# A decoder layer's attention heads: the first two row blocks of scores in one visit, and the hand-written queue orders that go with it

## Chip, cores and metric

The kernel runs on one core of a Trainium2 chip. The metric is the device time of one execution in microseconds, the median of several runs. The times before: 620.55 us, from 620.36 to 621.0 in three runs. TensorE is called PE below, VectorE DVE, ScalarE ACT and SyncE SP.

## What is computed

One decoder layer for 512 tokens of width 1024, in float32. A normed input goes through one input projection whose columns belong to two groups of heads; both norm and rotate their queries and keys.

```
h = rms_norm(x, attn_norm);  q, k, v per head = h @ w_in;  q, k = rope(rms_norm(q)), rope(rms_norm(k))
MoBA heads (8, width 64):  p = softmax(causal(q k^T / 8));  o = p v        (two key blocks of 256: all past blocks are kept)
diff heads (4, two maps):  p = softmax(map 0) - lam * softmax(map 1);  o = rms_norm(p v) * (1 - lam_init)
x = x + concat(o) @ w_out;  x = x + (silu(h2 @ w_gate) * (h2 @ w_up)) @ w_down,  h2 = rms_norm(x)
```

## The kernel before

**Stages.** The input is transposed and split in a high and a low part; then come eight head pairs, the output projection and the FFN. A pair is two MoBA heads (pairs 0 to 3) or one diff head with its two maps (pairs 4 to 7). Pairs 1 to 3 are one hardware loop on each engine, pairs 5 and 6 another; 0, 4 and 7 are written out.

**Fill.** While a pair's attention runs, PE also computes the projections of the next pair: `fill(n)` issues n of its 24 products. A product is three matmuls of 512 columns (lines 1483 to 1485): high by high, high by low and low by high parts. In pair 7 the fill is part of the output projection. All other PE work of a pair (scores, transposes, outputs) is plain f32.

**Attention of one pair.** The 512 queries are four row blocks of 128; block qt has keys 0 to 128(qt + 1). For each block: PE's `scores` (line 1547) writes two score rows, one for each head or map, to banks 2 and 3. DVE's `maxima` adds the causal mask on the diagonal (1021), reduces to the maxima (1024) and makes the bias (1027). ACT's `exps` (622) writes the probabilities and their sums to one of two buffers, block qt to buffer qt % 2. DVE's `norm` inverts the sums and scales the probabilities (1037 to 1046). PE's `turn_p` (1560) transposes them, ACT's `pt_copy` (632) copies the transposes to SBUF, and `heads_out` (1577, 1585) multiplies by the values. All blocks use the same two banks, so `scores` of a block wait until the exponentials of the block before have read them:

```
if from_(t, 1) or qt >= 1:
    pe.wait_ge(ex_s, t * 8 + 2 * qt)
```

**The next pair's queries and keys.** ACT's `q_evac` and `k_evac` read the projection and write its squares. SP's `rotate` (444) moves the halves of each head, four DMAs for each, behind the evacuation, and SP's weight loads (436) stand in the same queue. PE's `mean_squares` (1515) sums the squares, DVE's `scales` makes the reciprocal roots (921 to 979) and `q_rope` and `k_rope` rotate (984 to 988). PE's `spread_k` (1523) turns the key scales, and DVE's `k_norm` (1012) makes the keys that the next `scores` wait for. `project_hi` on ACT (549) and `project_lo` on DVE (946) split each weight tile; `turn_v` (1532) and `v_scale` (1004) turn the values.

**Diff heads.** The head output has a norm of its own: ACT's `o_squares` (642), DVE's `o_norm` (921 to 939, 1057), PE's `turn_o` (1594), then `mix_hi` on ACT (652) and `mix_lo` on DVE (1066). All are done in the pair after. MoBA heads have only `mix_hi` (649) and `mix_lo` (1063).

**Order.** Nothing schedules at run time. Every engine takes its instructions in the order in which the code lists them, and each waits on semaphores. DVE's order of a pair in the diff loop is

```
maxima 0, norm 0, maxima 1, v_scale, project_lo 2, norm 1, maxima 2, o_norm (pair before), maxima 3,
norm 2, norm 3, mix_lo (pair before), project_lo 3, q_rope, scales, k_rope, k_norm, project_lo 4
```

## Time and profile before

| | before |
|---|---|
| time, median of 3 runs | 620.55 us (620.36 to 621.0) |
| the profiled execution | 619.64 us |
| its span, first to last instruction | 617.8 us |
| granted TensorE clock, mean | 1.00 |
| busy share of the span: PE, DVE, ACT | 97%, 77%, 50% |

A busy share is an average over the span. Where one engine is nearly always busy, the gaps in its own list, and what ended each of them, say more than the shares of the others. A duration is that of one record; records of matmuls overlap, so the time that one takes from the engine is read from start to start.

### The profile page before, as it was taken

The numbers are of one execution on the slowest core, as the hardware profiler recorded it, in microseconds if no ns is written. First come the engines' busy times: TensorE is split into PE (matmuls) and PEld (weight loads), VectorE is DVE, ScalarE is ACT, GpSimd is POOL, SyncE is SP. The second block draws the span as 40 slices with busy tenths as digits, with TensorE's granted clock in tenths as the row PEclk, the third lists the DMA queues.
The fourth block names the chain that finished last, engine by engine and source line by source line (L and its number), as shares of the span: only waits on it lengthen the run. The fifth ranks groups of instructions, "written<-read, shape, count | busy, mean of one in ns | idle before, by whom it ended". The sixth has DMA issues, their size and how long they took to land.

```text
span 617.8 us, 10356 instructions
## 1 busy us (share of the span) xinstructions
PE 600.6 (97%) x3774; PEld 515.6 (83%) x3774; DVE 477.9 (77%) x787; ACT 311.6 (50%) x533; POOL 28.1 (5%) x28
## 2 busy tenths in 40 slices
PE   5999999999999899999999999999999999999997
PEld 5867677776778586879999999999999998888886
DVE  3867777687687788688878787788778877999774
ACT  5445546364545454444653645445443655555551
POOL 0000000000000000000000000000000012145200
PEclk9999999999999999999999999999999999999999
DMA  8324040322314052513413322244114459699901
GB/s 302 96 71 129 1 136 17 119 59 77 94 43 137 0 170 68 171 36 124 150 35 137 137 81 87 108 137 137 69 69 137 137 129 263 193 192 205 195 36 68
DMA packets 32953, 70.31 MB, mean 114 GB/s; under 512 B 3344, under 2 KB 3728, under 8 KB 32912
## 3 DMA queue, kind: packets, MB, share of 16 engines
q1 hardware_dynamic: 26896, 58.22, 28.1%
q0 software_dynamic: 6016, 11.54, 10.6%
q8 instruction: 27, 0.44, 0.3%
q14 instruction: 14, 0.11, 0.1%
HBM read 63.45 MB, written 2.10 MB: 106 GB/s over the span
## 4 chain that ended last, share of the span: by engine, by line
PE 89%; DVE 6%; ACT 2%; issue 2%; DMA 1%; DVEq 0%; SPq 0%; ACTq 0%
PE ps L1483 26%; PE ps L1484 25%; PE ps L1485 25%; PE ps L1547 3%; PE ps L1560 2%; PE ps L1515 2%; PE ps L1577 1%; PE ps L1624 1%; DVE w_lo L964 1%; ACT probs L622 1%; DVE w_lo L946 1%; PE ps L1585 1%; PE ps L1806 1%; DMA ident<-ident 1%; DVE residual L1215 0%
## 5 line engine op out<-in xcount | busy, mean ns | idle before, releaser
L1483 PE MATMUL ps<-h_sum_parts,w_hi 128*128 128x256 f32 x432 | 120.6, 279 | 0.7 <-ACT q_kept L806 0.7
L1484 PE MATMUL ps<-h_sum_parts,w_hi 128*128 128x256 f32 x432 | 120.9, 280 | 0.0
L1485 PE MATMUL ps<-h_sum_parts,w_lo 128*128 128x256 f32 x432 | 120.5, 279 | 0.0
L1483 PE MATMUL ps<-h_parts,w_hi 128*128 128x512 f32 x192 | 81.3, 423 | 2.6 <-DVE h_parts L1081 2.2
L1483 PEld LDWEIGHTS ps<-h_sum_parts,w_hi 128*128 128x128 f32 x432 | 81.2, 188 | 0.9 <-ACT q_kept L806 0.9
L1484 PEld LDWEIGHTS ps<-h_sum_parts,w_hi 128*128 128x128 f32 x432 | 81.1, 188 | 0.0
L1485 PEld LDWEIGHTS ps<-h_sum_parts,w_lo 128*128 128x128 f32 x432 | 80.8, 187 | 0.0
L1485 PE MATMUL ps<-h_parts,w_lo 128*128 128x512 f32 x192 | 75.4, 393 | 0.0
L1484 PE MATMUL ps<-h_parts,w_hi 128*128 128x512 f32 x192 | 75.1, 391 | 0.0
L622 ACT ACTIVATE probs<-ps,small 128x128 f32<-128x128 f32 (+3 forms) x64 | 39.0, 614 | 51.0 <-DVE small L1027 51.0
L1484 PE MATMUL ps<-w_lo,hidden_parts 128*128 128x512 f32 x154 | 59.9, 389 | 0.0
L1483 PE MATMUL ps<-w_hi,hidden_parts 128*128 128x512 f32 x154 | 59.9, 389 | 0.0
L1485 PE MATMUL ps<-w_hi,hidden_parts 128*128 128x512 f32 x154 | 59.9, 389 | 0.0
L1483 PE MATMUL ps<-h_first_parts,w_hi 128*128 128x256 f32 x192 | 53.7, 280 | 0.0
L1484 PE MATMUL ps<-h_first_parts,w_hi 128*128 128x256 f32 x192 | 53.7, 280 | 0.0
L1485 PE MATMUL ps<-h_first_parts,w_lo 128*128 128x256 f32 x192 | 53.6, 279 | 0.0
L1483 PEld LDWEIGHTS ps<-h_parts,w_hi 128*128 128x128 f32 x192 | 36.2, 189 | 19.7 <-issue 13.6
L964 DVE TENSOR_TENSOR w_lo<-w_raw,w_hi 128x1024 fp32r<-128x1024 f32 x29 | 35.3, 1222 | 16.4 <-ACT w_hi L584 16.4
L1485 PEld LDWEIGHTS ps<-h_parts,w_lo 128*128 128x128 f32 x192 | 36.0, 188 | 8.2
L964 DVE TENSOR_TENSOR w_lo<-w_raw_odd,w_hi 128x1024 fp32r<-128x1024 f32 x25 | 30.5, 1222 | 13.2 <-ACT w_hi L584 13.2
L1484 PEld LDWEIGHTS ps<-h_parts,w_hi 128*128 128x128 f32 x192 | 36.3, 189 | 5.3
L529 POOL DMA_DIRECT2D w_raw_odd<-wt x12 | 14.6, 1214 | 539.8 <-DVE w_lo L1323 539.8
(179 smaller groups left out, 1243.4 us busy)
## 6 DMA issues: line engine op xcount, KB each, us to landing
w_raw<-wt SPq DMA_DIRECT2D x61, 512.0 KB, 4.3
w_raw_odd<-wt SPq DMA_DIRECT2D x24, 512.0 KB, 4.1
w_raw_odd<-wt POOLq DMA_DIRECT2D x12, 512.0 KB, 7.6
down_raw<-wt SPq DMA_DIRECT2D x6, 512.0 KB, 9.2
w_raw<-wt POOLq DMA_DIRECT2D x5, 512.0 KB, 10.0
residual<-x SPq DMA_DIRECT2D x4, 512.0 KB, 5.5
q_rotated<-q_gained SPq DMA_DIRECT2D x32, 64.0 KB, 2.0
k_rotated<-k_gained SPq DMA_DIRECT2D x32, 64.0 KB, 2.0
```

The source lines that it names most:

```text
L529: pool.dma_start(down_raw("B11", c).rearrange("p (f n) -> p f n", n=SEQ), down_rows(role, c), accum_op=ALU.add).then_inc(tb_added[c], 16)
L622: nc.scalar.activation(PR[qt % 2][:, a, 0:W], ps[:, 2 + a, 0:W], ACT.Exp, bias=NB[:, i:i + 1], scale=RQ[:, i:i + 1], accum_out=SUM[:, i:i ...
L946: nc.vector.tensor_tensor(WL[:, slot], RAW[:, slot], WH[:, slot].bitcast(F32), ALU.subtract).then_inc(w_lo, 1)
L964: nc.vector.tensor_tensor(WL[:, n % SLOTS], product_source(n), WH[:, n % SLOTS].bitcast(F32), ALU.subtract).then_inc(c_lo, 1)
L1483: nc.tensor.matmul(dst, lh, rh, start=start, stop=False, skip_group_check=True)
L1484: nc.tensor.matmul(dst, lh, rl, start=False, stop=False, skip_group_check=True)
L1485: return nc.tensor.matmul(dst, ll, rh, start=False, stop=stop, skip_group_check=True)
L1515: ins = nc.tensor.matmul(ps[:, 7, c:c + 2], SQ[:, tt * P:(tt + 1) * P], IND, start=True, stop=True, skip_group_check=True)
L1547: ins = nc.tensor.matmul(ps[:, 2 + a, 0:W], QF[rows[a], qs], KF[rows[a], 0:W], start=True, stop=True, skip_group_check=True)
L1560: ins = nc.tensor.transpose(ps[:, bank, kt * P:(kt + 1) * P], PR[qt % 2][:, a, kt * P:(kt + 1) * P], ident[:])
L1577: ins = nc.tensor.matmul(ps[rows, 6, qs], VF[:, kt, rows], PT[:, a, kt, qs], start=kt == 0, stop=kt == TT - 1, skip_group_check=True)
L1585: ins = nc.tensor.matmul(ps[:, 6, qs], PT[:, 0, kt, qs], VF[:, kt], start=kt == 0, stop=kt == qt, skip_group_check=True)
```

## The change

The four visits of a pair (one for each block) become three: blocks 0 and 1, block 2, block 3. The scores of block 0 go to columns 256 to 384 of their banks and those of block 1 to 0 to 256, so that both diagonals lie side by side at columns 128 to 384. One mask addition and one bias serve both, with a reduction for each; one reciprocal serves both in `norm`. In the MoBA pairs the transposes of block 0 go to columns 384 to 512 of the bank that takes those of block 1, and both are copied once block 1's are there.

The orders of PE, DVE and ACT are written anew for three visits. Shown are the functions and the two loops; pairs 0, 4 and 7 follow the same pattern. Some places in it: `o_norm` stands ahead of `maxima` of the second visit and `mix_lo` ahead of that of the third; `k_rope` stands ahead of `scales`, and `project_lo(., 4)` ahead of `k_norm`; `pt_copy` of block 2 stands ahead of the last exponentials. On PE, the fills in the MoBA loop all stand ahead of `heads_out`, where one stood between its two parts; between the last scores and the last transposes are now one product, the transposes of block 2 and four products. In pair 7 `turn_v` comes after the first scores and four products, where it came first.

```diff
+VISITS = ((0, 1), (2,), (3,))
+NV = len(VISITS)
+def score_at(qt):
+    return 2 * P if qt == 0 else 0
...
+        def turned_at(qt, moba):
+            return 3 * P if moba and qt == 0 else 0
...
-            def exps(t, qt, moba):
-                W = (qt + 1) * P
-                act.wait_ge(nb_s, t * 4 + (qt + 1))
-                for a in range(2):
-                    i = 2 * qt + a
...
+            def exps(t, v, moba):
+                act.wait_ge(nb_s, t * NV + (v + 1))
+                for qt in VISITS[v]:
+                    W = (qt + 1) * P
+                    at = score_at(qt)
+                    for a in range(2):
+                        i = 2 * qt + a
...
             def pt_copy(t, qt, moba):
                 for a in maps(moba):
-                    act.wait_ge(pt_s, turned(t, qt, a, moba))
+                    act.wait_ge(pt_s, turned(t, max(qt, 1) if moba else qt, a, moba))
...
             with act.Fori(1, MOBA_PAIRS) as t:
+                project_hi(t + 1, 2)
                 exps(t, 0, True)
+                q_evac(t + 1, False)
+                exps(t, 1, True)
                 pt_copy(t, 0, True)
-                exps(t, 1, True)
-                project_hi(t + 1, 2)
+                pt_copy(t, 1, True)
                 project_hi(t + 1, 3)
+                pt_copy(t, 2, True)
                 exps(t, 2, True)
-                pt_copy(t, 1, True)
-                q_evac(t + 1, False)
-                exps(t, 3, True)
                 k_evac(t + 1, False)
-                pt_copy(t, 2, True)
                 pt_copy(t, 3, True)
                 project_hi(t + 1, 4)
                 v_evac(t + 1)
...
             with act.Fori(MOBA_PAIRS + 1, PAIRS - 1) as t:
                 project_hi(t + 1, 2)
                 exps(t, 0, False)
+                o_squares(t - 1)
+                q_evac(t + 1, True)
+                exps(t, 1, False)
                 pt_copy(t, 0, False)
-                exps(t, 1, False)
-                o_squares(t - 1)
+                pt_copy(t, 1, False)
+                mix_hi(t - 1, False)
+                project_hi(t + 1, 3)
+                pt_copy(t, 2, False)
                 exps(t, 2, False)
-                project_hi(t + 1, 3)
-                q_evac(t + 1, True)
-                pt_copy(t, 1, False)
-                exps(t, 3, False)
                 k_evac(t + 1, True)
-                pt_copy(t, 2, False)
-                mix_hi(t - 1, False)
                 pt_copy(t, 3, False)
                 project_hi(t + 1, 4)
                 v_evac(t + 1)
...
+            def maxima(t, v):
+                n = t * NV + (v + 1)
+                first, blocks = VISITS[v][0], len(VISITS[v])
+                i = slice(2 * first, 2 * (first + blocks))
+                at = P if v == 0 else first * P
+                diagonal = ps[:, 2:4, at:at + blocks * P].rearrange("p a (b k) -> p a b k", b=blocks)
                 dve.wait_ge(sc_s, n)
-                nc.vector.tensor_tensor(diagonal, diagonal, mask[:].unsqueeze(1).broadcast_to([P, 2, P]),
+                nc.vector.tensor_tensor(diagonal, diagonal,
+                                        mask[:].unsqueeze(1).unsqueeze(1).broadcast_to([P, 2, blocks, P]),
                                         ALU.add).then_inc(masked, 1)
                 dve.wait_ge(masked, n)
-                nc.vector.tensor_reduce(MX[:, i], ps[:, 2:4, 0:W], AX.X, ALU.max).then_inc(mx_s, 1)
+                for qt in VISITS[v]:
+                    s0 = score_at(qt)
+                    ins = nc.vector.tensor_reduce(MX[:, 2 * qt:2 * qt + 2], ps[:, 2:4, s0:s0 + (qt + 1) * P], AX.X,
+                                                  ALU.max)
+                ins.then_inc(mx_s, 1)
...
+            def norm(t, v, moba):
+                first, blocks = VISITS[v][0], len(VISITS[v])
+                i, last = 2 * first, 2 * (first + blocks)
+                dve.wait_ge(ex_s, t * 8 + last)
+                nc.vector.reciprocal(RS[:, i:last], SUM[:, i:last]).then_inc(rs_s, 1)
...
             with dve.Fori(1, MOBA_PAIRS) as t:
                 maxima(t, 0)
+                project_lo(t + 1, 2)
+                v_scale(t)
                 norm(t, 0, True)
                 maxima(t, 1)
-                v_scale(t)
                 norm(t, 1, True)
                 maxima(t, 2)
-                project_lo(t + 1, 2)
+                project_lo(t + 1, 3)
                 norm(t, 2, True)
-                maxima(t, 3)
-                project_lo(t + 1, 3)
-                norm(t, 3, True)
                 q_rope(t + 1)
+                k_rope(t + 1)
                 scales(t + 1)
-                k_rope(t + 1)
+                project_lo(t + 1, 4)
                 k_norm(t + 1)
-                project_lo(t + 1, 4)
                 mix_lo(t, True)
...
             with dve.Fori(MOBA_PAIRS + 1, PAIRS - 1) as t:
                 maxima(t, 0)
+                project_lo(t + 1, 2)
+                v_scale(t)
                 norm(t, 0, False)
+                o_norm(t - 1)
                 maxima(t, 1)
-                v_scale(t)
-                project_lo(t + 1, 2)
                 norm(t, 1, False)
+                mix_lo(t - 1, False)
                 maxima(t, 2)
-                o_norm(t - 1)
-                maxima(t, 3)
+                project_lo(t + 1, 3)
                 norm(t, 2, False)
-                norm(t, 3, False)
-                mix_lo(t - 1, False)
-                project_lo(t + 1, 3)
                 q_rope(t + 1)
+                k_rope(t + 1)
                 scales(t + 1)
-                k_rope(t + 1)
+                project_lo(t + 1, 4)
                 k_norm(t + 1)
-                project_lo(t + 1, 4)
...
-            def scores(t, qt):
+            def scores(t, v):
+                first = VISITS[v][0]
...
-                if from_(t, 1) or qt >= 1:
-                    pe.wait_ge(ex_s, t * 8 + 2 * qt)
+                if from_(t, 1) or v >= 1:
+                    pe.wait_ge(ex_s, t * 8 + 2 * first)
                 rows = (slice(0, HEAD), slice(HEAD, P))
-                for a in range(2):
-                    ins = nc.tensor.matmul(ps[:, 2 + a, 0:W], QF[rows[a], qs], KF[rows[a], 0:W], start=True,
-                                           stop=True, skip_group_check=True)
+                for qt in VISITS[v]:
+                    W = (qt + 1) * P
+                    at = score_at(qt)
+                    for a in range(2):
+                        ins = nc.tensor.matmul(ps[:, 2 + a, at:at + W], QF[rows[a], qt * P:W], KF[rows[a], 0:W],
+                                               start=True, stop=True, skip_group_check=True)
...
             with pe.Fori(1, MOBA_PAIRS) as t:
                 fill = filler(t + 1)
                 fill(1)
                 scores(t, 0)
+                fill(3)
+                turn_v(t)
+                fill(4)
+                scores(t, 1)
+                fill(1)
+                turn_p(t, 0, True)
+                turn_p(t, 1, True)
+                fill(3)
+                scores(t, 2)
+                fill(1)
+                turn_p(t, 2, True)
+                fill(4)
+                turn_p(t, 3, True)
                 fill(2)
-                turn_v(t)
-                fill(1)
-                scores(t, 1)
-                turn_p(t, 0, True)
-                fill(4)
-                scores(t, 2)
-                fill(4)
-                turn_p(t, 1, True)
-                scores(t, 3)
-                fill(6)
-                turn_p(t, 2, True)
                 mean_squares(t + 1)
-                turn_p(t, 3, True)
                 fill(5)
                 heads_out(t, 0, True)
                 spread_k(t + 1)
-                fill(1)
                 heads_out(t, 1, True)
...
             with pe.Fori(MOBA_PAIRS + 1, PAIRS - 1) as t:
                 fill = filler(t + 1)
                 fill(1)
                 scores(t, 0)
+                fill(3)
+                turn_v(t)
+                fill(4)
+                scores(t, 1)
                 fill(1)
-                turn_v(t)
+                turn_p(t, 0, False)
+                turn_p(t, 1, False)
+                fill(2)
+                turn_o(t - 1)
                 fill(1)
-                scores(t, 1)
-                turn_p(t, 0, False)
+                scores(t, 2)
+                fill(1)
+                turn_p(t, 2, False)
                 fill(4)
-                scores(t, 2)
-                fill(4)
-                turn_p(t, 1, False)
-                fill(1)
-                scores(t, 3)
-                fill(1)
-                turn_o(t - 1)
-                fill(5)
-                turn_p(t, 2, False)
-                fill(1)
+                turn_p(t, 3, False)
+                fill(2)
                 mean_squares(t + 1)
-                turn_p(t, 3, False)
                 fill(5)
                 heads_out(t, 0, False)
                 spread_k(t + 1)
                 heads_out(t, 1, False)
```

## Rows read from the trace of the kernel before

**Rows 1.** Part 1 of the page: busy time of each engine, share of the span, instructions

```profile
PE 600.6 (97%) x3774; PEld 515.6 (83%) x3774; DVE 477.9 (77%) x787; ACT 311.6 (50%) x533; POOL 28.1 (5%) x28
```

**Rows 2.** The list of PE's waits: total us, times, longest us

```profile
PE ps L1547 <- ACT probs L622: 2.1, 5, 0.6
PE ps L1547 <- DVE k_ready L1012: 1.6, 2, 0.9
PE ps L1532 <- DVE k_ready L1012: 1.3, 1, 1.3
...
PE ps L1560 <- DVE probs L1046: 0.4, 2, 0.2
```

**Rows 3.** The timeline of PE in pair 5: start us, duration us, instruction

```profile
181.29 0.92 PE L1547 MATMUL ps<-k_ready,q_ready 64*128 64x384 f32 x4
...
186.01 1.13 PE L1547 MATMUL ps<-k_ready,q_ready 64*128 64x512 f32 x4
187.07 0.50 PE L1483 MATMUL ps<-h_parts,w_hi 128*128 128x512 f32 x1
...
187.87 0.60 PE L1594 MATMUL ps<-ident,o_normed 128*128 128x128 f32 x4
188.23 0.48 PE L1483 MATMUL ps<-h_parts,w_hi 128*128 128x512 f32 x1
...
191.75 0.49 PE L1560 MATMUL ps<-ident,probs 128*128 128x128 f32 x3
...
201.02 0.48 PE L1483 MATMUL ps<-h_parts,w_hi 128*128 128x512 f32 x1
...
202.68 0.49 PE L1547 MATMUL ps<-k_ready,q_ready 64*128 64x128 f32 x4 [0.72 <-DVE k_ready L1012]
```

**Rows 4.** The timeline of DVE in pair 5

```profile
178.58 0.69 DVE L1024 TENSOR_REDUCE small<-ps 128x2 f32<-128x512 f32 x1
...
179.99 1.22 DVE L946 TENSOR_TENSOR w_lo<-w_raw,w_hi 128x1024 fp32r<-128x1024 f32 x1
...
183.88 0.16 DVE L921 SCALAR_TENSOR_TENSOR small<-small 128x4 f32<-128x4 f32 x1
...
185.66 0.69 DVE L1057 TENSOR_TENSOR o_normed<-ps,small 128x512 f32<-128x512 f32 x1
187.19 0.43 DVE L1021 TENSOR_TENSOR ps<-ps,mask 128x256 f32<-128x256 f32 x1 [0.83 <-PE ps L1547]
...
191.23 0.75 DVE L1046 SCALAR_TENSOR_TENSOR probs<-probs,small 128x512 f32<-128x512 f32 x1
...
193.62 0.75 DVE L1066 SCALAR_TENSOR_TENSOR mixed_parts<-ps,small,mixed_parts 128x512 f32 x1 [1.57 <-ACT mixed_parts L652]
```

**Rows 5.** The timeline of ACT in pair 5

```profile
176.77 0.45 ACT L622 ACTIVATE probs<-ps,small 128x128 f32<-128x128 f32 x1
...
180.13 0.56 ACT L622 ACTIVATE probs<-ps,small 128x256 f32<-128x256 f32 x1
...
181.59 0.23 ACT L642 ACTIVATION_READ_ACCUMULATOR q_squared<-ps 128x1 f32 x1
...
185.13 0.19 ACT L622 ACTIVATION_READ_ACCUMULATOR probs<-ps,small 128x1 f32 x1
...
187.22 0.39 ACT L632 ACTIVATE probsT<-ps 128x256 f32<-128x256 f32 x1
...
192.66 0.68 ACT L652 ACTIVATE mixed_parts<-ps,small 128x512 f32 x1
```

**Rows 6.** The timeline of PE in pair 2

```profile
103.06 1.13 PE L1547 MATMUL ps<-k_ready,q_ready 64*128 64x512 f32 x4
```

**Rows 7.** The timeline of DVE in pair 2

```profile
108.42 0.48 DVE L1041 TENSOR_SCALAR probs<-probs,small 128x512 f32<-128x512 f32 x1
```

**Rows 8.** The timeline of SP's DMA issues in pair 5

```profile
191.84 2.41 SPq L444 DMA_DIRECT2D k_rotated<-k_gained  x4
```

**Rows 9.** Part 6 of the page, DMA issues: count, KB each, median us to landing

```profile
k_rotated<-k_gained SPq DMA_DIRECT2D x32, 64.0 KB, 2.0
```

More of the change, by code:

```diff
@@ L991, in q_rope @@
                 if from_(p, 1):
[L992 removed]
+                    dve.wait_ge(sc_s, p * NV)
                 rope(p, QG, QR, QS, QF, q_ev, q_rot, q_step)
@@ new lines, in norm @@
+            def norm(t, v, moba):
[3 more added lines that the diff above has]
+                nc.vector.reciprocal(RS[:, i:last], SUM[:, i:last]).then_inc(rs_s, 1)
+                dve.wait_ge(rs_s, t * NV + (v + 1))
+                if not moba:
+                    nc.vector.scalar_tensor_tensor(out=NL[:, first:first + blocks], in0=SUM[:, i:last:2], scalar=MLAM,
+                                                   in1=RS[:, i + 1:last:2], op0=ALU.mult,
+                                                   op1=ALU.mult).then_inc(lr_s, 1)
+                    dve.wait_ge(lr_s, t * NV + (v + 1 - NV * MOBA_PAIRS))
+                for qt in VISITS[v]:
+                    W = (qt + 1) * P
+                    p0, p1 = PR[qt % 2][:, 0, 0:W], PR[qt % 2][:, 1, 0:W]
+                    if moba:
+                        nc.vector.tensor_scalar(p0, p0, RS[:, 2 * qt:2 * qt + 1], None, ALU.mult).then_inc(pn_s, 1)
+                        nc.vector.tensor_scalar(p1, p1, RS[:, 2 * qt + 1:2 * qt + 2], None,
+                                                ALU.mult).then_inc(pn_s, 1)
+                    else:
+                        nc.vector.scalar_tensor_tensor(out=p0, in0=p1, scalar=NL[:, qt:qt + 1], in1=p0, op0=ALU.mult,
+                                                       op1=ALU.add).then_inc(pn_s, 1)
+                if not moba and v == NV - 1:
+                    sums = SUM.rearrange("p (t a) -> p t a", a=2)[:, :, 0]
+                    nc.vector.scalar_tensor_tensor(out=EO, in0=sums, scalar=EPS, in1=sums, op0=ALU.mult,
+                                                   op1=ALU.mult).then_inc(eo_s, 1)
@@ L1188, in _ @@
                 k_norm(t + 1)
-                project_lo(t + 1, 4)
             maxima(7, 0)
             project_lo(8, 2)
-            maxima(7, 1)
             v_scale(7)
             norm(7, 0, False)
+            o_norm(6)
+            maxima(7, 1)
             norm(7, 1, False)
+            mix_lo(6, False)
             maxima(7, 2)
-            o_norm(6)
-            maxima(7, 3)
             norm(7, 2, False)
-            mix_lo(6, False)
-            norm(7, 3, False)
             out_lo(G_OUT + 3)
@@ L1555, in turn_p @@
                     pe.wait_ge(pn_s, n)
-                    if from_(t, 1) or qt >= 1:
+                    if moba and qt == 1:
+                        if from_(t, 1):
+                            pe.wait_ge(pt_ev, n - 4)
+                    elif from_(t, 1) or qt >= 1:
                         pe.wait_ge(pt_ev, n - 2)
-                    bank = 4 + (a if moba else qt % 2)
+                    bank, at = 4 + (a if moba else qt % 2), turned_at(qt, moba)
                     for kt in range(qt + 1):
-                        ins = nc.tensor.transpose(ps[:, bank, kt * P:(kt + 1) * P],
+                        ins = nc.tensor.transpose(ps[:, bank, at + kt * P:at + (kt + 1) * P],
                                                   PR[qt % 2][:, a, kt * P:(kt + 1) * P], ident[:])
@@ L1770, in _ @@
             fill(3)
+            turn_v(7)
+            fill(4)
             scores(7, 1)
-            fill(3)
-            scores(7, 2)
-            fill(2)
+            fill(1)
             turn_p(7, 0, False)
@@ L1777, in _ @@
             fill(2)
-            scores(7, 3)
             turn_o(6)
-            fill(5)
+            fill(1)
+            scores(7, 2)
+            fill(1)
             turn_p(7, 2, False)
-            fill(2)
+            fill(4)
             turn_p(7, 3, False)
-            fill(3)
+            fill(4)
             heads_out(7, 0, False)
```

154 lines of the change are left out of this document (59 added, 95 removed).

## Prediction

> **What bounds the kernel now.** The first part of the page comes first: TensorE (PE) is busy 97% of the span, VectorE (DVE) 77% [rows 1]. PE sets the end, so the change can move the time in two ways only: by how much PE is given to do, and by how long it stands waiting. PE's own waits come next. In the eight head pairs it stands for ACT's exponentials ahead of a scores matmul five times, for the normed keys three times and for the normed probabilities twice: 2.1 + 1.6 + 1.3 + 0.4 = 5.4 us in ten waits [rows 2]. That is all that a better order can win back. Each costs a little more than is listed. Five products behind a transpose take 191.75 - 188.23 = 3.52 us, 0.69 each and 0.09 more for the first; so from the lone product at 201.02 to the scores behind it should pass 0.78 and 0.09 for the switch of form, 0.87, and 1.66 passed: 0.79 were lost where 0.72 is listed [rows 3]. Ten waits cost 5.4 + 10 x 0.075 = 6.2 us.
>
> **PE's own work.** No matmul is added or removed: each pair keeps its 24 products, scores, transposes and outputs. Merging the scores of blocks 0 and 1 saves one switch from products to a 64-row matmul, 0.09 us; eight pairs give -0.7. The moved pieces split PE's other f32 work into as many stretches as before in pairs 4 to 7, and into one more in pairs 1 to 3, where two transposes no longer run straight into scores. I put that at nothing, between 0 and 0.1 us a pair.
>
> **What DVE and ACT save** is small and hidden. One mask addition over 2 x 256 elements takes 0.69 us (a 512-element operation that reads PSUM) in place of two of 0.43 [rows 4]; one bias, one reciprocal and, in pairs 4 to 7, one scale go. PE waits for none of them once the first visit is covered (below). The profile speaks against grouping here: DVE at 77% [rows 1] is not full, yet PE waits for it [rows 2]. The Trainium skill, Perfetto Trace Analysis, section Optimizing Scalar/DVE Operations, says that grouping into larger operations helps a saturated engine, and that an engine which is not saturated but leaves gaps on others may serve better with smaller pieces. By the first half DVE's saving would count; by the second it adds nothing to the sum, and the rows side with the second.
>
> So the question is what PE has to do while each chain that it needs runs on DVE and ACT. Each chain is timed on the same instructions before, each cover on PE's new list.
>
> **First visit (blocks 0 and 1).** The records of the 384- and 512-column scores are 0.92 and 1.13 us, 0.21 per 128 columns, and the next matmul starts 0.07 ahead of their end [rows 3]; so 128 columns cost 0.43, 256 0.64, and the merged scores end after 1.13. Then come mask 0.69, reductions of about 0.4 and 0.69 [rows 4], a bias of 0.16, four exponentials of 0.45, 0.45, 0.56 and 0.66 with the last accumulator read [rows 5], and the hops: 5.4 us. PE has 1.07 of scores, three products, the V transposes (0.36, as turn_o) and four products, 6.5. So the waits ahead of the second scores, up to 0.6 now, go. The split of the third weight tile and the V scaling now stand between bias and reciprocal on DVE: 1.22 + 0.69 = 1.9 us [rows 4] inside ACT's 2.1 of exponentials, so nothing; without that cover, 1.9, which PE's spare microsecond would half hide.
>
> **Second visit (block 2).** From the start of the scores to the end of the exponentials pass 4.03 us (181.29 to 185.32) [rows 3, 5]. PE's cover in pairs 0 to 3 is 0.85 + 0.80 + six transposes 0.54 + three products 2.16 + 0.09 = 4.4, in pair 4 4.2: enough. In pairs 5 to 7 o_norm of the pair before stands ahead of this mask. It starts when the first visit's probabilities are normed, 6.65 after the first scores (the squares it needs end at 6.5: four on ACT behind the exponentials, 1.1 us) and runs 2.47 (183.88 to 186.35) [rows 4, 5]. The mask starts at about 9.04 where PE would allow 6.5 + 0.97 = 7.48: 1.56 late. Cover: 0.85 + 0.80 + 0.27 + two products 1.46 + turn_o 0.36 + 0.77 + 0.09 = 4.60. Need: 4.03 + 1.56 + 0.04 = 5.63. **PE waits 1.03** ahead of the third scores, three times: 3.1. Ends: 0 were o_norm hidden, 1.6 had PE nothing to spare; the sums put it near the middle.
>
> **Third visit (block 3)** is where the loss lies. Before, the transposes of block 2 began 191.75 - 186.01 = 5.74 us after the last scores, and those of block 3 came behind a product and the mean squares. Now one product, block 2's transposes and four products lie between: 1.06 + 0.80 + 0.27 + 2.84 = 4.97 in pairs 4 to 7 [rows 3]. The chain from the last scores to the last probabilities is 191.98 - 186.01 = 5.97 [rows 3, 4]. With 0.1 for the hop **pair 4 waits 1.1**. In pairs 5 to 7 mix_lo stands ahead of the mask on DVE, behind mix_hi on ACT. ACT reaches mix_hi after two probability copies (0.39 the longer, overlapped) 0.3 us behind the start of the third scores; it takes 0.68, DVE starts 0.28 after its end [rows 4, 5], so mix_lo runs from 1.25 to 2.0 and the mask starts at 1.9 where it would at 1.18. **PE waits 1.1 + 0.72 = 1.8**, three times: 5.5. Ends per pair: 1.0 with mix_lo hidden, 2.1. In the MoBA pairs six transposes make the cover 1.06 + 0.80 + 0.54 + 2.84 = 5.24; the first map's probabilities come 108.42 + 0.1 - 103.06 = 5.45 after the scores [rows 6, 7], and ACT's copies of block 2, now ahead of the exponentials, hold these by 0.07: **0.35**, four times, 1.4. Ends: 0 and 0.6 each.
>
> **The key chain.** k_rope now precedes the scales. Its rotated keys come by four DMAs that SP issues in 2.41 us behind k_evac, each 2.0 to landing [rows 8, 9]. In pairs 5 and 6 k_evac ends 6.6 after the last scores' start, the keys land at 10.4 to 11, k_rope ends by 12.4, scales and spread take 2.3: 14.7. PE reaches spread_k at 15.2, 0.5 to spare; in pair 0 it is 0.2 to 0.8. So nothing, with 0.5 a pair as the other end. The fourth weight split fits where DVE waited for spread_k anyway. SP's load of the next pair's third tile follows the rotation: issued 8.4 after the last scores, wanted at the pair's end, after 16. The waits for keys ahead of pairs 1, 6 and 7 go, since DVE no longer runs that split between k_norm and the next mask, and pair 7's V transposes come behind products.
>
> **Sum.** Removed: 6.2 + 0.7 = 6.9. New: 3.1 + 1.1 + 5.5 + 1.4 = 11.1. Net +4.2 us, all ahead of the FFN, where PE hardly waits and nothing takes it up. The profiled execution took 619.64 us with a span of 617.8 and would become 623.8; the median shown, 620.55, is 0.9 higher, and on its scale the forecast is 624.8.
>
> **Rivals.**
> - *DVE is not held: no change.* If o_norm and mix_lo fall into idle time, 3.1 + 3 x 0.72 = 5.3 go and 619.5 is left. For it: both are short, and DVE idles in every pair. Against: DVE takes its queue in order and both stand ahead of a mask that PE needs; mix_lo waits 1.57 us for ACT even now [rows 4]. Chance 0.09.
> - *The last transposes are covered: faster.* If PE lost nothing ahead of block 3's transposes, 1.1 + 5.5 + 1.4 = 8.0 go: 616.8. It decides at a chain of 4.97 us in pairs 4 to 7. For it: ACT and DVE do less per pair. Against: the 5.97 began directly behind the scores and held no other work. Chance 0.06. The Trainium skill's rule on grouping, with DVE counted as saturated, would end on this side.
> - *The key chain slips: slower still.* If the keys land a microsecond later, spread_k and the next pair's first scores wait, some 0.3 in each of seven pairs: +2, 626.8. For it: 0.5 to spare or less. Against: the landing is steady at 2.0 [rows 9]. Chance 0.13.
> - The forecast: 0.72.
>
> **How the numbers follow.** A measurement of this kernel can tell about 0.2%, 1.2 us, from no change. The forecast and the slipped key chain are slower, 0.85; DVE not held is the same, 0.09; 0.06 faster. Half of each new wait's bounds gives the forecast 622 to 627 on its own; with the key chain the range is 621.9 to 627.5. It leaves out the first two rivals, 0.15 together.
>
> **What would show it.** PE should wait for DVE ahead of block 3's transposes once in each pair, about 0.35 in the first four and 1 to 2 in the last four, and for ACT ahead of the last scores in pairs 5 to 7, about 1 each. The waits ahead of the second scores and for normed keys should be gone, and pairs 5 and 6 should take some 29.5 us from first scores to first scores, pairs 1 to 3 some 28.1. The prediction is wrong if PE's waits in the pairs sum to under 6 us, or if spread_k or a pair's first scores wait.

## The result and the profile after

The changed kernel took 623.27 us (median of five runs, 622.4 to 624.7), the kernel before 620.5 beside it: a ratio of 1.0048, 95% interval 1.0035 to 1.0061. It is slower by some 2.8 us, where 4.2 were forecast and 624.8 us lies 1.5 above the median. The profiled execution took 624.7 us, with a span of 622.9.

Part 1 of the page after:

```profile
PE 599.6 (96%) x3774; PEld 515.1 (83%) x3774; DVE 472.9 (76%) x759; ACT 310.2 (50%) x533; POOL 28.1 (5%) x28
```

DVE has 28 instructions fewer and 5 us less to do [rows 1], and the time rose all the same. PE has exactly as many instructions as before; its share fell by one point. The list of PE's waits after (total us, times, longest us) says where that point went:

```profile
PE ps L1576 <- DVE probs L1068: 5.6, 4, 1.6
...
PE ps L1495 <- DVE h_parts L1103: 3.3, 1, 3.3
PE ps L1560 <- ACT probs L638: 3.1, 3, 1.3
PE ps L1535 <- DVE k_rstd_spread L987: 0.9, 1, 0.9
```

Line 1576 is the transpose of the probabilities, 1560 the scores, 1535 the spread of the key scales. None of the ten waits of before is left [rows 2]. In their place stand four ahead of block 3's transposes, three ahead of the last scores and one for the key scales, 9.6 us; the 3.3 belongs to the start-up, ahead of everything that was changed. Pair 5 has one of each kind. PE's timeline there:

```profile
181.66 0.92 PE L1560 MATMUL ps<-k_ready,q_ready 64*128 64x384 f32 x4
...
187.61 1.13 PE L1560 MATMUL ps<-k_ready,q_ready 64*128 64x512 f32 x4 [1.30 <-ACT probs L638]
...
194.35 0.65 PE L1576 MATMUL ps<-ident,probs 128*128 128x128 f32 x4 [1.64 <-DVE probs L1068]
...
203.83 0.66 PE L1535 MATMUL ps<-ident,k_rstd_spread 128*128 128x128 f32 x4 [0.90 <-DVE k_rstd_spread L987]
```

At none of these three places had PE waited in this pair before: the last scores stand in [rows 3] without a wait, and the other two places read

```profile
194.48 0.63 PE L1560 MATMUL ps<-ident,probs 128*128 128x128 f32 x4
...
199.71 0.66 PE L1523 MATMUL ps<-ident,k_rstd_spread 128*128 128x128 f32 x4
```

PE's wait of 0.72 for the keys, at the pair's end [rows 3], is gone. The timeline of DVE shows what stood ahead of each mask (1034):

```profile
180.88 0.18 DVE L1053 RECIPROCAL small<-small 128x4 f32<-128x4 f32 x1 [0.75 <-ACT probs L638]
...
181.36 0.75 DVE L1068 SCALAR_TENSOR_TENSOR probs<-probs,small 128x128 f32<-128x128 f32 x2
182.02 0.15 DVE L933 SCALAR_TENSOR_TENSOR small<-small 128x4 f32<-128x4 f32 x1
...
183.80 0.69 DVE L1079 TENSOR_TENSOR o_normed<-ps,small 128x512 f32<-128x512 f32 x1
184.41 0.42 DVE L1034 TENSOR_TENSOR ps<-ps,mask 128x256 f32<-128x256 f32 x1
...
187.59 0.17 DVE L1053 RECIPROCAL small<-small 128x2 f32<-128x2 f32 x1 [1.57 <-ACT probs L638]
...
188.85 0.75 DVE L1088 SCALAR_TENSOR_TENSOR mixed_parts<-ps,small,mixed_parts 128x512 f32 x1 [0.18 <-issue]
189.52 0.42 DVE L1034 TENSOR_TENSOR ps<-ps,mask 128x256 f32<-128x256 f32 x1
```

From 182.02 to 184.41 DVE does `o_norm` of the pair before, and the second mask follows it without a gap, although its scores had ended by 182.6. From 188.85 it does `mix_lo`, and the third mask starts 1.91 us behind its scores; 1.9 was forecast. The key scales are late for another reason. SP's timeline has the issue of the four rotations, and DVE's the work on them:

```profile
194.15 2.41 SPq L458 DMA_DIRECT2D k_rotated<-k_gained  x4
```

```profile
196.22 0.68 DVE L996 TENSOR_TENSOR k_roped<-k_gained,cos 128x512 f32<-128x512 f32 x1
199.98 0.69 DVE L998 TENSOR_TENSOR k_rotated<-k_rotated,sin 128x512 f32<-128x512 f32 x1 [3.08 <-DMA k_rotated<-k_gained]
```

SP began to issue the four rotations at 194.15, so DVE had the rotated keys 5.8 us later; in pairs 1 to 3 of the same trace it is 3.8 to 3.9. The view of that tile has a landing of 4.0 us among the 32, twice the median that I took [rows 9]:

```profile
DMA to landing us min/median/max: 1.9/2.0/4.0
```

It is pair 5's last rotation, and no accident of this execution: the same landing took 2.6 to 4.1 us in 11 of the 13 profiled executions, the kernel before among them, whose own view shows it, and 2.0 in experiments 3 and 8. Why it is long in this pair was not looked into.

```profile
DMA to landing us min/median/max: 1.9/2.0/3.0
```

**How the runs are compared.** A time holds the start-up too, which is not part of the change and varies by 1 to 2 us between executions of one kernel (last section). So beside the times stands the attention stage of each profiled execution: from the first product of pair 1's projections to the start of the last matmuls of pair 7's output. Before it is 252.11 - 33.78 = 218.33 us, after 256.98 - 35.54 = 221.44: +3.1. The times expected for experiments 1 to 4 and 6 start from the changed kernel's 623.27, with 620.5 for the kernel before beside it. Beside the experiments the kernel before took 1 us less, so those times are to be read 1 us lower.

| kernel | median us | ratio to before, 95% | attention stage us |
|---|---|---|---|
| before | 620.5, 619.2 to 619.6 beside the experiments | 1 | 218.33 |
| changed | 623.27 | 1.0048 (1.0035 to 1.0061) | 221.44 |
| 1 products ahead of block 3's transposes | 618.98 | 0.9994 (0.9981 to 1.0008) | 217.95 |
| 2 scales ahead of the key rotation | 622.04 | 1.0038 (1.0023 to 1.0053) | 220.05 |
| 3 `mix_lo` later | 621.54 | 1.0016 (1.0004 to 1.0029) | 218.91 |
| 4 `o_norm` earlier | 617.98 | 0.9965 (0.9952 to 0.9978) | 216.81 |
| 5 edits 1 to 4 | 612.02 | 0.9883 (0.9867 to 0.9899) | 210.81 |
| 6 four visits on DVE and ACT | 622.63 | 1.0051 (1.0036 to 1.0066) | 221.68 |
| 7 edits 1 and 2 | 616.68 | 0.9955 (0.9942 to 0.9968) | 214.98 |
| 8 edits 2, 3 and 4 | 617.32 | 0.9959 (0.9946 to 0.9972) | 215.71 |
| 9 edits 1 to 4, output split earlier | 612.34 | 0.9877 (0.9861 to 0.9894) | 209.79 |
| 10 as 9, four visits on DVE and ACT | 612.16 | 0.9885 (0.9870 to 0.9900) | 210.24 |
| 11 as 9, a product between the first two scores | 615.28 | 0.9929 (0.9915 to 0.9942) | 213.51 |

### The profile page after: what moved, and what is told of

Same layout as the page of the kernel before. It is cut to its first block, busy times and chain, and to the rows that moved or that the text cites. A ratio compares the mean times of both kernels' runs of the same rounds, so it can differ in the third digit from the quotient of the medians.

```text
span 622.9 us, 10287 instructions
## 1 busy us (share of the span) xinstructions
PE 599.6 (96%) x3774; PEld 515.1 (83%) x3774; DVE 472.9 (76%) x759; ACT 310.2 (50%) x533; POOL 28.1 (5%) x28
## 4 chain that ended last, share of the span: by engine, by line
PE 82%; DVE 8%; ACT 4%; issue 3%; DMA 2%; SPq 1%; ACTq 0%; DVEq 0%
PE ps L1495 24%; PE ps L1496 24%; PE ps L1497 23%; PE ps L1560 3%; ACT probs L638 2%; PE ps L1527 2%; PE ps L1576 2%; DVE small L1040 2%; PE ps L1593 2%; DMA w_raw<-wt 1%; PE ps L1601 1%; DVE probs L1068 1%; DVE ps L1034 1%; DVE w_lo L976 1%; DMA k_rotated<-k_gained 1%
```

## The experiments

### 1 to 4: one suspected cost each

**1. More cover ahead of block 3's transposes.** PE's order alone: two products move in pairs 1 to 6, one in pairs 0 and 7. Shown for pairs 5 and 6:

```diff
-                fill(4)
-                turn_p(t, 3, False)
-                fill(2)
+                fill(6)
+                turn_p(t, 3, False)
                 mean_squares(t + 1)
```

> The products that stood behind block 3's transposes (two a pair in pairs 1 to 6, one in pairs 0 and 7) now stand ahead of them; TensorE's order alone is changed. In the profile of the changed kernel TensorE waits there 0.90, 1.64, 1.62 and 1.40 us in pairs 4 to 7 and about 0.3 in the MoBA pairs. My theory (the cover is too short): two products add 1.4 us of cover, so 0, 0.2, 0.2 and 0.7 us are left in pairs 4 to 7 and nothing in the MoBA pairs; 4.5 to 5.5 us go and the time is 618 to 619 us, a ratio to the kernel before of 0.996 to 0.998. Rival (the key chain binds next): the rotated keys come by DMA and do not move, so TensorE reaches the spread of the key scales 1.4 us earlier and stands there instead, 2.3 us in pair 5 (0.9 now) and some 0.5 to 1 in pairs 4 and 6; only 1.5 to 2.5 us go, 621 us.

The list of PE's waits:

```profile
PE ps L1560 <- ACT probs L638: 3.1, 3, 1.3
...
PE ps L1576 <- DVE probs L1068: 1.2, 3, 0.7
PE ps L1535 <- DVE k_rstd_spread L987: 0.7, 2, 0.4
```

The waits ahead of block 3's transposes fell from 5.6 to 1.2 us (0.27, 0.26 and 0.72 in pairs 5 to 7), as the theory has it; pairs 1 to 3 took 27.6 us where they had taken 27.97, so 0.38 each had been lost there in waits that PE's list doesn't name. In the changed kernel's timeline of the weight loads (PEld) they show as a gap ahead of those transposes, here in pair 2:

```profile
108.69 0.86 PEld L1576 LDWEIGHTS ps<-ident,probs 128*128 128x128 f32 x8 [0.55 <-DVE probs L1064]
```

Yet the stage is only 3.5 us shorter, and the ratio fell by 0.0054, 3.3 us, where the theory had 4.5 to 5.5 and the rival 1.5 to 2.5. A wait of 0.55 for the split output weights is new, in pair 7. The waits for the key scales came to 0.7 in two places, 0.42 in pair 0 and 0.27 in pair 5, where the rival had 2.3; in pairs 4 and 6, where it had 0.5 to 1, there was none. But pair 5's 0.27 hides something, since the clock fell there. PE's busy time and granted clock there (the columns: stretch, us, busy us and instructions of PE, PEld, DVE, ACT, POOL, clock, DMA share, GB/s):

```profile
188.00:192.00 4.00, 3.73 (x27) 3.12 (x25) 3.36 (x9) 3.08 (x6) 0.00 (x0) 1.00 0.13 33
192.00:196.00 4.00, 4.00 (x13) 3.22 (x14) 1.29 (x3) 0.22 (x1) 0.00 (x0) 0.60 0.73 204
196.00:200.00 4.00, 3.73 (x26) 3.24 (x25) 3.54 (x13) 1.57 (x2) 0.00 (x0) 0.98 0.25 97
```

The clock's mean was 0.60 in the middle stretch. In PE's timeline the matmuls of a product, else 0.39 us long and 0.23 apart, are 0.63 long and 0.43 apart:

```profile
193.52 0.63 PE L1496 MATMUL ps<-h_parts,w_hi 128*128 128x512 f32 x1
193.94 0.63 PE L1497 MATMUL ps<-h_parts,w_lo 128*128 128x512 f32 x1
...
199.06 0.66 PE L1535 MATMUL ps<-ident,k_rstd_spread 128*128 128x128 f32 x4 [0.27 <-DVE k_rstd_spread L987]
```

Nine of them, from 192.72 to 196.37, took 3.65 us instead of 9 x 0.23 = 2.07: 1.6 us lost. DVE's timeline shows that this cost PE next to nothing in the end:

```profile
195.21 0.69 DVE L998 TENSOR_TENSOR k_rotated<-k_rotated,sin 128x512 f32<-128x512 f32 x1 [2.68 <-DMA k_rotated<-k_gained]
...
198.58 0.43 DVE L987 COPY k_rstd_spread<-small 128x512 f32<-128x512 f32 x1
```

DVE stood for the rotated keys, whose last landing took 3.6 us, and not for PE, so PE's clock did not set when the key scales came. At full clock PE would have been there 1.6 earlier and stood some 1.9 us, an estimate from 0.27 + 1.6. So the theory was right ahead of block 3's transposes, and the rival, by this estimate, in pair 5: the key chain binds there next. Experiment 7 has the same order on PE with the scales moved as well, and pair 5 in 28.19 us instead of 30.27.

**2. The scales ahead of the key rotation**, the order of before:

```diff
-                k_rope(t + 1)
                 scales(t + 1)
+                k_rope(t + 1)
```

> VectorE computes the scales ahead of the key rotation again, as the kernel before did; nothing else is changed. If the key chain's place costs time (the rival that I gave 0.13), TensorE's wait for the key scales in pair 5, 0.90 us, goes and 0.9 us with it, 622.4 us, and VectorE stands less for the four DMAs of the rotated keys; the normed keys come some 0.5 us later, and a pair's first scores may wait for them. If the slip in pair 5 is only a late landing that comes and goes, the time stays at 623.3 within 0.5 and the 0.90 appears in another place or not at all. The waits ahead of block 3's transposes (5.6 us in pairs 4 to 7) stay in either case.

The wait for the key scales is gone, the others stay at 5.6 and 3.1, and no wait for normed keys came: pair 5 takes 29.54 us from first scores to first scores instead of 30.66. The ratio fell by 0.001, which the intervals can't tell from nothing; the trace can: the stage is 1.4 us shorter, 1.1 of it in pair 5. The late landing was there all the same, 4.1 us in pair 5:

```profile
DMA to landing us min/median/max: 1.9/2.0/4.1
```

So it is the place that decides whether PE feels it: with the scales ahead, DVE has made them by the time that the keys land. The wait takes both, since experiment 3, with the changed kernel's order and a landing of 2.0, has none.

**3. `mix_lo` behind block 3's norm** in pairs 5 to 7:

```diff
-                mix_lo(t - 1, False)
                 maxima(t, 2)
                 project_lo(t + 1, 3)
                 norm(t, 2, False)
+                mix_lo(t - 1, False)
```

> In pairs 5 to 7 mix_lo of the pair before comes behind block 3's norm on VectorE instead of ahead of its mask; nothing else is changed. My theory (mix_lo holds the third mask by 0.7 us): the waits ahead of block 3's transposes fall from 1.64, 1.62 and 1.40 to about 0.9, 0.9 and 0.7 us, 2.1 us in all, and the time to about 621.1 us; pair 4's 0.90 stays. Rival (VectorE is not held, mix_lo fills time in which it would wait for the scores): the waits stay within 0.2 us each and the time at 623.3.

PE's timeline in pairs 4, 5, 6 and 7:

```profile
164.22 0.66 PE L1576 MATMUL ps<-ident,probs 128*128 128x128 f32 x4 [0.91 <-DVE probs L1068]
...
193.04 0.66 PE L1576 MATMUL ps<-ident,probs 128*128 128x128 f32 x4 [0.91 <-DVE probs L1068]
...
221.72 0.66 PE L1576 MATMUL ps<-ident,probs 128*128 128x128 f32 x4 [0.91 <-DVE probs L1068]
...
250.03 0.66 PE L1576 MATMUL ps<-ident,probs 128*128 128x128 f32 x4 [0.92 <-DVE probs L1068]
```

The waits of the three pairs fell by 0.73, 0.71 and 0.48 us, to what pair 4 has, which has no `mix_lo`: 1.9 in all. That `mix_lo` held the mask, by some 0.7 in pairs 5 and 6, is shown; the rival, that it fills idle time, is out. The ratio fell by 0.0032, 2.0 us; the wait for the key scales is absent here (above), and one of 0.51 for the split output weights is new, in pair 7, where `mix_lo` now stands ahead of that split. The rest, 0.9 in each of pairs 4 to 7, is the short cover by itself.

**4. `o_norm` off the second mask's way** in pairs 5 to 7:

```diff
-                exps(t, 0, False)
                 o_squares(t - 1)
+                exps(t, 0, False)
...
                 maxima(t, 0)
-                project_lo(t + 1, 2)
-                v_scale(t)
-                norm(t, 0, False)
                 o_norm(t - 1)
+                norm(t, 0, False)
                 maxima(t, 1)
+                v_scale(t)
+                project_lo(t + 1, 2)
                 norm(t, 1, False)
```

> In pairs 5 to 7 the squares of the pair before's output come ahead of the first visit's exponentials on ScalarE, and o_norm behind the first maxima on VectorE, where it no longer stands ahead of the second mask; the V scaling and the split of the third weight tile go behind the second maxima. My theory (o_norm holds the second mask by about 1.5 us): the waits ahead of the last scores, 1.30, 1.10 and 0.74 us in pairs 5 to 7, fall to 0.2 or less, 3 us in all, and the time to about 620.2 us, unless the later split of the third weight tile or the later squares make a new wait ahead of the second scores (up to 0.5 each). Rival (the second visit's cover is short by itself): 0.5 us or more is left in each, and the time falls by 1 us at most.

All three waits ahead of the last scores are gone, and more than that: 618.0 us, where 620.2, read 1 lower, was expected. The list of PE's waits shows the rest:

```profile
PE ps L1576 <- DVE probs L1068: 4.4, 4, 1.2
...
PE ps L1535 <- DVE k_rstd_spread L987: 1.0, 1, 1.0
```

Ahead of block 3's transposes 1.2 us went as well. In the changed kernel PE's last scores begin only when the exponentials end, so that block 2's norm (187.59, above) starts with them; here it starts 0.34 us ahead of them:

```profile
183.73 0.16 DVE L1053 RECIPROCAL small<-small 128x2 f32<-128x2 f32 x1
```

```profile
184.07 1.13 PE L1560 MATMUL ps<-k_ready,q_ready 64*128 64x512 f32 x4
```

So `mix_lo` is done sooner and the third mask follows its scores by 1.50 us instead of 1.91. `o_norm` in its place thus cost 3.1 ahead of one visit and 1.2 ahead of the next. The edit also puts the V scaling and the third weight split behind the second mask. In the changed kernel these two held nothing: DVE stood 0.75 us for the exponentials behind them (180.88, above), and it is `o_norm` that fills the time up to the mask. The 1.2 is no sum with experiment 3's 1.9, since `mix_lo` is what passes it on.

### 5, 7 and 8: together

> All four edits together: the products ahead of block 3's transposes, the scales ahead of the key rotation, mix_lo behind block 3's norm, the squares early and o_norm behind the first maxima. My theory (each wait has its own cause, so the gains add up): with o_norm moved alone, 4.4 us of waits ahead of block 3's transposes and 1.0 ahead of the key scales were left, and with the products moved alone only 1.2 of the former; together under 0.5 us is left of TensorE's waits in the eight pairs, and the time is 613 to 614.5 us, a ratio of 0.989 to 0.992 to the kernel before. Rival (something behind these waits becomes the bound, the key chain or the next pair's normed keys): 1.5 to 3 us of new waits, for the key scales or ahead of a pair's first scores, and 615 to 617 us.

612.0 us, 1 below the range of the theory, though the interval of its ratio reaches into it, and 1.2% below the kernel before. Of PE's waits in the pairs the list keeps two:

```profile
PE ps L1495 <- DVE w_out_parts L967: 1.2, 1, 1.2
...
PE ps L1576 <- DVE probs L1068: 0.2, 1, 0.2
```

The 1.2 is for the split output weights, in pair 7; the theory had under 0.5 in all and did not see it. The key chain does not take the place of the waits removed. The gains of the four do not add up: one by one they shorten the stage by 3.5, 1.4, 2.5 and 4.6 us, 12.0, and together by 10.6. Two subsets show which of them overlap.

> The products ahead of block 3's transposes, as in the run that moved them alone, and the scales ahead of the key rotation. That run left 0.7 us of waits for the key scales, 1.2 ahead of block 3's transposes and 3.1 ahead of the last scores, and its clock fell in pair 5. If the scales' place is what TensorE meets once it comes earlier: no wait for the key scales is left, some 0.7 us less than with the products alone, 618.0 to 618.5 us; if the rotated keys themselves are late, the wait goes over to the next pair's first scores, up to 0.7 us, and the time stays at 619.

No wait for the key scales and none for the keys: the first answer. The time came out 1.3 us below the 618.0 that I had reckoned from experiment 1. Its list of waits had only 0.7 for the key scales, since the fallen clock hid most of pair 5's; with the scales moved, pair 5 is 2.1 us shorter at a clock of 1.00. The stage is 6.5 us shorter than the changed kernel's, where one by one the two edits gave 4.9: alone, experiment 1 met the late keys of pair 5.

> VectorE's three edits without TensorE's: the scales ahead of the key rotation, mix_lo behind block 3's norm, the squares early and o_norm behind the first maxima. My theory (four products, one transpose group and the scores are less than the chain of block 3 even when VectorE holds nothing ahead of it): 0.9 us of wait is left ahead of block 3's transposes in each of pairs 4 to 7 and some 0.3 in the MoBA pairs, none ahead of the last scores or for the key scales; with 3.6 us of listed waits against the 1.4 of the run with all four, 615 to 616 us. Rival (the wait in pairs 5 to 7 is all VectorE's order): the waits are gone in pairs 5 to 7, only pair 4's 0.9 stays, and the time is 613 us.

0.91 us were left in each of pairs 4 to 7, as the theory has it, and PE waited for none of the other causes but 0.51 for the split output weights in pair 7, so PE's short cover is a cost of its own. The stage is 4.9 us longer than with the products moved too, and the time above my 615 to 616: pairs 1 to 3 take 0.38 us more each than in experiment 5, and pairs 4 to 6 take 1.16 or 1.17 more for the 0.91 that is listed. Against the changed kernel the stage is 5.7 us shorter, where edits 2 to 4 one by one gave 8.5: here is the overlap.

### 9: the output split earlier

> All four edits, and in pair 7 the split of the output weight tile (1.21 us on VectorE) moved from behind mix_lo into the 1.70 us that VectorE waits for block 3's exponentials. With all four edits TensorE waited 1.21 us for that tile and 0.23 for the last probabilities. Theory: the 1.21 goes and nothing takes its place, 610.8 us, 0.986 of the kernel before. Rival (the heads' outputs and the output products behind them meet the next late step, as the mixing of pair 6): 0.5 us or more comes back, 611.3 to 612 us.

```diff
             maxima(7, 2)
+            out_lo(G_OUT + 3)
             norm(7, 2, False)
             mix_lo(6, False)
-            out_lo(G_OUT + 3)
```

The wait of 1.21 is gone; 0.17 for `mix_lo`'s output came, and the stage is 1.0 us shorter than in experiment 5. The time is not: 612.34 against 612.02. The start-up is in it: in the profiled execution the clock fell there (last section), which made its mean 0.997, and the mean is 0.997 in three of its four executions against one of four in experiment 5. Of the two no winner can be named by time; both beat the kernel before by 1.2%.

### 6, 10 and 11: what the shared visit itself is worth

Four visits again on DVE and ACT, the scores of blocks 0 and 1 still back to back on PE:

```diff
-VISITS = ((0, 1), (2,), (3,))
+VISITS = ((0,), (1,), (2,), (3,))
+GROUPS = ((0, 1), (2,), (3,))
...
+            def maxima(t, g):
+                for v in GROUPS[g]:
+                    maxima_visit(t, v)
```

> Blocks 0 and 1 have a mask, a bias, a reciprocal and a scale each again (four visits), with their scores still back to back and everything else in the new order; the exponentials wait for both biases. VectorE does some 0.9 us more in the first visit of a pair. My theory (what the shared visit saves on VectorE is hidden behind TensorE's products, 1.1 us to spare): no new wait ahead of the second scores; in pairs 5 to 7 o_norm starts 0.1 to 0.3 us later and the waits ahead of the last scores grow by as much; 0 to 1 us more than the changed kernel in all, 623.3 to 624.3 us. Rival (sharing the visit is what pays): 0.9 us more in each of the eight pairs, 7 us, about 630 us.

1.0051 against 1.0048. The waits ahead of the last scores grew from 3.1 to 3.7 us, as expected. What the shared visit takes off DVE is worth nothing measurable here.

> The same as the run before it, but blocks 0 and 1 with a mask, a bias, a reciprocal and a scale each again, their scores back to back. Theory (what the shared visit saves on VectorE and ScalarE is hidden by TensorE's cover): within 0.5 us of it. Rival (with TensorE's waits gone, VectorE's 0.9 us a pair come onto the path): 1 to 7 us slower, seen as waits ahead of the second or last scores.

It is worth nothing with PE's waits gone either: 612.16 us against 612.34, a stage 0.45 longer. So the gain of experiment 9 over the kernel before does not come from sharing DVE's work. It was larger than the waits and the switch that I had counted, and the next run looks for the rest on PE: in experiment 9, one product is put back between the two scores.

```diff
                 for qt in VISITS[v]:
+                    if qt == 1:
+                        fill(1)
                     W = (qt + 1) * P
...
                 scores(t, 0)
-                fill(3)
+                fill(2)
                 turn_v(t)
```

> As the run with all four edits and the split moved (0.9877 of the kernel before), but one product stands again between the scores of block 0 and those of block 1, in all eight pairs; VectorE's and ScalarE's shared visit stays. My theory (a run of 64-row matmuls costs TensorE 0.21 us once and 0.21 per 128 columns, so that block 0's and block 1's scores cost 0.42 + 0.63 apart and 0.85 together, and a product ahead of a run costs 0.09 more): 0.30 us a pair, 2.4 us in all, pairs 1 to 3 take 27.9 us from first scores to first scores instead of 27.6, and 614.3 us, 0.991 to 0.992; no wait is added. Rival (that scores stand together costs TensorE only one switch less, 0.09 a pair, as I forecast): 0.7 us, 27.7 us a pair, 612.8 us, 0.989.

PE's timeline of this run in pair 1, then of experiment 9 at the same place:

```profile
63.70 0.49 PE L1562 MATMUL ps<-k_ready,q_ready 64*128 64x128 f32 x4
64.12 0.50 PE L1495 MATMUL ps<-h_parts,w_hi 128*128 128x512 f32 x1
64.46 0.40 PE L1496 MATMUL ps<-h_parts,w_hi 128*128 128x512 f32 x1
64.69 0.39 PE L1497 MATMUL ps<-h_parts,w_lo 128*128 128x512 f32 x1
65.01 0.70 PE L1562 MATMUL ps<-k_ready,q_ready 64*128 64x256 f32 x4
65.65 0.50 PE L1495 MATMUL ps<-h_parts,w_hi 128*128 128x512 f32 x1
```

```profile
63.21 0.93 PE L1560 MATMUL ps<-k_ready,q_ready 64*128 64x128 f32 x8
64.07 0.50 PE L1495 MATMUL ps<-h_parts,w_hi 128*128 128x512 f32 x1
```

Apart, the scores take 0.42 + 0.64 us and the product between them 0.89, where one behind another takes 0.69; together the scores take 0.86. That is 0.20 + 0.20 = 0.40 us a pair, and pairs 1 to 3 take 27.99 us instead of 27.59, pairs 5 and 6 26.73 instead of 26.33. The rival, my forecast's 0.09, is out; the theory's 0.30 was still short, because a product pays at both of its ends. The stage grew by 3.7 us: 2.4 in pairs 1 to 6, and 0.6 and 0.8 in pairs 0 and 7, more than the 0.40 accounts for; pair 0 has a new wait of 0.15 for the exponentials, and the rest was not looked into.

## Why the prediction was right, and which terms were off

The sign, the mechanism and the range held: PE sets the end, DVE's saving counts for nothing, and the two pieces of the pair before that stand ahead of the masks cost more than the waits removed. Experiment 9 gives a scale for the sum, since hardly a wait is left in its stage (0.4 us, all in pair 7): before stands 218.33 - 209.79 = 8.5 us above it, the changed kernel 221.44 - 209.79 = 11.65. The forecast had 6.9 removed and 11.1 new.

- **PE's own work: wrong in size, by the largest amount.** The merged scores were put at 1.07 us from start to start, the sum of 0.43 and 0.64 (a record of 1.13), with only a switch of 0.09 saved. Eight matmuls in one run take 0.86 (a record of 0.93); the fixed part of 0.21 that each run of scores has is paid once, and the product that had stood between them no longer pays at both ends. 0.40 a pair in pairs 1 to 6 (experiment 11), 3.2 if the other two are like them, where 0.7 was taken. The extra stretch in pairs 1 to 3, bounded by 0 and 0.1, eats part of that: they gain 27.9 - 27.6 = 0.3 at full cover. The rows that I had read gave 0.21 per 128 columns for 384 and 512 columns [rows 3], and 0.92 less three times that already left a fixed 0.29 in every run: merging had to save it once. I added two runs instead.
- **Removed waits: right.** Ten went, and those ahead of the second scores and for the keys did not come back.
- **First visit: right.** No wait ahead of the second scores.
- **Second visit: right.** 1.30, 1.10 and 0.74 us, 3.1 in all, where 1.03 three times was forecast, and `o_norm` is the cause (experiment 4; the other two pieces that moved had held nothing). That it would also delay the third visit, 0.4 a pair, I had not seen as a cost of its place; it is inside the next term.
- **Third visit: right.** Pair 4 stood 0.90 (forecast 1.1) and pairs 5 to 7 1.64, 1.62 and 1.40 (1.8 each), 0.73, 0.71 and 0.48 of it from `mix_lo` (0.72; experiment 3). The MoBA pairs lose 0.38 (0.35; experiment 1, from pairs 1 to 3), in a wait that PE's list doesn't name: it shows only as the gap ahead of the weight load. That 0.35 came so near is luck in part: the prediction's own figures, 5.45 + 0.07 - 5.24, give 0.28, so that four pairs are 1.1 and not 1.4, and its sum by them is 3.9 and not 4.2.
- **Key chain: wrong in one pair.** It was put at nothing, with 0.5 a pair as the other end; it slipped in pair 5 alone, 0.9, where the last landing took 4.0 us instead of 2.0 (the trace's longest of 32). Against the rival stood that the landing is steady at 2.0 [rows 9]; that is a median, and the trace of before already had 3.0 in this pair. The order of before hides even 4.1 (experiment 2). The rival with 0.3 in each of seven pairs came true by half in sum, all of it in one pair.

Pairs 5 and 6 took 30.66 and 29.39 us from first scores to first scores (29.5 forecast; the first with the slip), pairs 1 to 3 27.97 (28.1). By its own mark, that it is wrong if the spread of the key scales waits, one pair of seven speaks against it. The forecast was too high because 1.6 us too little was taken off and 0.5 too little put on, two errors that in part cancel; that is 1.1 of the 1.4 between 4.2 and 2.8, and the rest is within the scatter of the start-up. The merged scores had no bound of their own in the range.

The Trainium skill, Perfetto Trace Analysis, section Optimizing Scalar/DVE Operations, says that larger groups help a saturated engine and smaller pieces may serve one that leaves gaps on others. DVE, busy for 76% of the span, isn't saturated, and experiments 6 and 10 agree with the first half so far: the larger group won nothing, and shared or apart the visits differ by less than 0.1%. The second half no run here bears out: in smaller pieces nothing was ready sooner, and PE's waits ahead of the last scores were 3.7 us instead of 3.1 (experiment 6).

## What to carry to other kernels

Where one engine is busy nearly all the time, a reorder is worth what it does to that engine's own list: for each chain on the others, compare its length with what the bound engine has to do meanwhile, and let no deferred work of another loop step stand ahead of the first instruction of such a chain. Then price a merge on the bound engine itself, start to start and with what stands between: here putting two runs of small matmuls together was worth 0.40 us a pair, and sharing the vector engine's work around them nothing. And test the parts one at a time: a change that was 0.5% slower as a whole was, with four pieces of its order moved, 1.2% faster.

## What the runs showed of the hardware

**A product pays at both ends of a run of other matmuls.** Between two runs of 64-row scores three 512-column matmuls take 0.89 us from start to start, between other products 0.69 (experiment 11).

**The clock in the start-up.** PE waits there for DVE's split of the input. In the five profiled executions in which that wait took 2.9 to 3.4 us (changed, 3, 8, 9 and 11) the granted clock fell behind it; in the eight others, with 2.0 to 2.7 us, it stayed at 1.00 there. The changed kernel's stretches, in the columns of experiment 1:

```profile
12.00:16.00 4.00, 1.04 (x3) 0.88 (x4) 3.07 (x4) 4.00 (x7) 0.00 (x0) 0.81 0.73 274
16.00:20.00 4.00, 4.00 (x15) 3.24 (x14) 4.00 (x7) 3.42 (x5) 0.00 (x0) 0.77 0.19 78
20.00:24.00 4.00, 4.00 (x19) 3.30 (x19) 3.66 (x16) 1.93 (x3) 0.00 (x0) 1.00 0.00 0
```

PE was busy for 1.04 of the first 4 us, and over the first 8 us of these rows the clock, which is at 2.4 or at 1.2 GHz, was granted at a mean of 0.8. The first projection product began at 34.6 to 35.5 us in those five and at 33.2 to 33.9 in the eight: 1 to 2 us of scatter that no edit here explains. What sets it was not tried, nor why the clock fell in pair 5 of experiment 1, where PE had stood only 1.29 and 0.27 us, and not in the changed kernel, where it stood 1.30 and 1.64 at the same places.

**A landing that is late in one place.** Of the 32 rotations of the keys in an execution, pair 5's last takes 2.6 to 4.1 us to land in 11 of the 13 profiled executions, where the median is 2.0. A median hides it, and a chain with 0.5 us to spare meets it.
